# One convolution tap moved from TensorE to VectorE in the projection stage of an encoder layer, with gate features and convolutions placed anew among its tiles

## The diff under test

For the first seven blocks the convolution's last tap leaves TensorE: VectorE multiplies the shifted input by the tap's weight, adds the four-tap sum out of PSUM, and writes f32 to one of three buffers (`tap`, laid over `wo`), from which ScalarE takes Silu. The last block keeps five taps. From block 1 on the gate features go in twos ahead of the values in tiles 2 and 3, and the convolutions stand 0, 2, 3, 3. VectorE's part comes last in its tile.

```diff
@@ -179,6 +179,7 @@
                 qn = [sb(p1, "qn%d" % i, [128, 640], BF16) for i in range(3)]
                 q_st = [sb(p1, "q_st%d" % i, [128, 4, 512], BF16) for i in range(2)]
                 qk_st = [sb(p1, "qk_st%d" % i, [128, 512], BF16) for i in range(4)]
+                tap = [wo.bitcast(F32)[:, i, :] for i in range(3)]
                 so_st = [sb(p1, "so_st%d" % i, [128, 512], BF16) for i in range(4)]
                 v_st = [sb(p1, "v_st%d" % i, [128, 4, 4, 129], BF16) for i in range(2)]
                 wa = [raw[i][:].rearrange("p a b -> p (a b)")[:, 0:4096].rearrange("p (k n) -> p k n", k=8) for i in range(2)]
@@ -192,6 +193,8 @@
                 dve_r, dve_qn, pe_qkT, act_T = (sem(n) for n in ("dve_r", "dve_qn", "pe_qkT", "act_T"))
                 pe_fm, act_fm, pe_v, dve_v, pe_conv, act_conv = (sem(n) for n in ("pe_fm", "act_fm", "pe_v", "dve_v", "pe_conv", "act_conv"))
                 pool_edge, dve_dg, dve_ones = sem("pool_edge"), sem("dve_dg"), sem("dve_ones")
+                dve_conv = sem("dve_conv")
+                CF, NC = ((), (0, 1), (2, 3, 4), (5, 6, 7)), 8 * (NB - 1)
 
 
                 def conv_st(n):
@@ -206,13 +209,18 @@
                         if b < NB:
                             cv_order.append(("v", 4 * b + ti))
                         if b:
-                            cv_order += [("c", 8 * (b - 1) + f) for f in ((), (0, 1), (2, 3, 4, 5, 6), (7,))[ti]]
+                            cv_order += [("c", 8 * (b - 1) + f) for f in CF[ti]]
                 cv_place = {u: m for m, u in enumerate(cv_order)}
 
                 def wait_cv_free(m):
                     if m >= 2:
                         kind, i = cv_order[m - 2]
-                        pe.wait_ge(dve_v if kind == "v" else act_conv, i + 1)
+                        if kind == "v":
+                            pe.wait_ge(dve_v, i + 1)
+                        elif i < NC:
+                            pe.wait_ge(dve_conv, i + 1)
+                        else:
+                            pe.wait_ge(act_conv, i + 1)
 
                 def edges_done(b):
                     return 16 if b == NB - 1 else 2 * b + 3
@@ -239,6 +247,7 @@
 
                     def load_q(qb):
                         sp.wait_ge(pe_fm, 12 * NB)
+                        sp.wait_ge(pe_v, NT)
                         sp.wait_ge(q_out[0], 16)
                         sp.dma_start(out=q_t[qb % 2][:], in_=q_s[qb]).then_inc(q_in[qb % 2], 16)
 
@@ -316,6 +325,7 @@
                             pool.tensor_copy(old[:, :, 514:516], now[:, :, 2:4]).then_inc(pool_edge, 1)
                             if tb >= 2:
                                 pool.wait_ge(pe_conv, 8 * (tb - 1))
+                                pool.wait_ge(dve_conv, 8 * (tb - 1))
                             pool.tensor_copy(now[:, :, 0:2], old[:, :, 512:514]).then_inc(pool_edge, 1)
                             if tb == NB - 1:
                                 pool.memset(now[:, :, 514:516], 0.0).then_inc(pool_edge, 1)
@@ -383,8 +393,9 @@
                         if f == 0:
                             pe.wait_ge(pool_edge, edges_done(b))
                             pe.wait_ge(act_fm, 12 * b + 8)
-                        for k5 in range(5):
-                            mm = pe.matmul(ps[6 + m % 2][:, :], Dg[:, f, k5, :], raw[b % 2][:, f, k5:k5 + 512], start=(k5 == 0), stop=(k5 == 4))
+                        k0, k1 = (0, 4) if n < NC else (0, 5)
+                        for k5 in range(k0, k1):
+                            mm = pe.matmul(ps[6 + m % 2][:, :], Dg[:, f, k5, :], raw[b % 2][:, f, k5:k5 + 512], start=(k5 == k0), stop=(k5 == k1 - 1))
                         mm.then_inc(pe_conv, 1)
 
                     for tb in range(NB):
@@ -411,6 +422,9 @@
                                     pe.wait_ge(win_in[3], 16)
                                 for f in range(4):
                                     feature(tb, 4 * ti + f)
+                            if tb and ti >= 2:
+                                for f in range(4 + 2 * ti, 6 + 2 * ti):
+                                    feature(tb, f)
                             if p == 0:
                                 pe.wait_ge(win_in[2], 16)
                             values(p)
@@ -421,15 +435,13 @@
                             if tb:
                                 if tb == 1 and ti == 1:
                                     pe.wait_ge(dve_dg, 40)
-                                for f in ((), (0, 1), (2, 3, 4, 5, 6), (7,))[ti]:
+                                for f in CF[ti]:
                                     conv(8 * (tb - 1) + f)
-                            if ti == 3:
-                                if tb == 0:
-                                    pe.wait_ge(win_in[4], 16)
+                            if p == 3:
+                                pe.wait_ge(win_in[4], 16)
                                 for f in range(8, 12):
                                     feature(tb, f)
-                                if tb == 0:
-                                    turn_x(1, 3)
+                                turn_x(1, 3)
 
                     for f in range(4):
                         conv(8 * (NB - 1) + f)
@@ -458,12 +470,22 @@
 
                     def conv(n):
                         m = cv_place[("c", n)]
-                        act.wait_ge(pe_conv, n + 1)
+                        if n < NC:
+                            act.wait_ge(dve_conv, n + 1)
+                        else:
+                            act.wait_ge(pe_conv, n + 1)
                         if n == 8 * NB - 4:
                             act.wait_ge(v_out[0], 64 * (NB // 2))
                         elif 4 <= n < 8 * NB - 4:
                             act.wait_ge(qk_out[n % 4], 16 * (n // 4))
-                        act.activation(out=conv_st(n), in_=ps[6 + m % 2][:, :], func=AF.Silu, bias=convb[:, n % 8:n % 8 + 1]).then_inc(act_conv, 1)
+                        act.activation(out=conv_st(n), in_=tap[n % 3] if n < NC else ps[6 + m % 2][:, :], func=AF.Silu, bias=convb[:, n % 8:n % 8 + 1]).then_inc(act_conv, 1)
+
+                    def gate(n):
+                        o, tb = n % 12 - 8, n // 12
+                        act.wait_ge(pe_fm, n + 1)
+                        if tb:
+                            act.wait_ge(so_out[o], 16 * tb)
+                        act.activation(out=so_st[o][:], in_=ps[4 + n % 2][:, :], func=AF.Sigmoid).then_inc(act_fm, 1)
 
                     for tt in range(4):
                         square(tt)
@@ -487,11 +509,15 @@
                                         act.wait_ge(ada_mod, 4)
                                         if tb >= 2:
                                             act.wait_ge(pe_conv, 8 * (tb - 1))
+                                            act.wait_ge(dve_conv, 8 * (tb - 1))
                                     act.copy(out=raw[tb % 2][:, f, 2:514], in_=ps[4 + n % 2][:, :]).then_inc(act_fm, 1)
+                            if tb and ti >= 2:
+                                for f in range(4 + 2 * ti, 6 + 2 * ti):
+                                    gate(12 * tb + f)
                             if p >= 2:
                                 turned(p - 2)
                             if tb:
-                                for f in ((), (0, 1), (2, 3, 4, 5, 6), (7,))[ti]:
+                                for f in CF[ti]:
                                     conv(8 * (tb - 1) + f)
                             if p == 0:
                                 for i2 in range(4):
@@ -499,12 +525,9 @@
                             if tb + 2 < NB:
                                 for i2 in (((), (0,), (1, 2), (3,)) if tb else ((), (), (0, 1), (2, 3)))[ti]:
                                     square(4 * (tb + 2) + i2)
-                        for o in range(4):
-                            n = 12 * tb + 8 + o
-                            act.wait_ge(pe_fm, n + 1)
-                            if tb:
-                                act.wait_ge(so_out[o], 16 * tb)
-                            act.activation(out=so_st[o][:], in_=ps[4 + n % 2][:, :], func=AF.Sigmoid).then_inc(act_fm, 1)
+                        if tb == 0:
+                            for f in range(8, 12):
+                                gate(f)
                     for f in range(4):
                         conv(8 * (NB - 1) + f)
                     turned(NT - 2)
@@ -605,6 +628,15 @@
                             turned_x(tb + 1, ti if tb else ti - 1)
                         if p == 3:
                             turned_x(1, 3)
+                        if tb:
+                            for f in CF[ti]:
+                                n = 8 * (tb - 1) + f
+                                m = cv_place[("c", n)]
+                                dve.wait_ge(pe_conv, n + 1)
+                                if n >= 3:
+                                    dve.wait_ge(act_conv, n - 2)
```

(5 more changed lines are left out.)

## What the kernel has to compute

```python
h = modulate(rms_norm(x, norm_mix_g[l]), sh1, sc1)      # (4096, 1024) per core
proj = h @ w_in[l]
q_a, k_a, v_a, qk_m, v_m, o_m, gates = jnp.split(proj, splits, axis=-1)
...
def centred_depthwise_conv(x, w, b):                    # width 5, 1024 channels
    y = lax.conv_general_dilated(x, w[:, None, :].astype(x.dtype), window_strides=(1,),
                                 padding=[(2, 2)], dimension_numbers=('NWC', 'WIO', 'NWC'), feature_group_count=ch)
    return y + b.astype(x.dtype)
...
qk = jax.nn.silu(centred_depthwise_conv(qk_pre, conv_w, conv_b))
... h * jax.nn.sigmoid(o_pre)
```

## Where the time went without the edit

| | |
|---|---|
| median of 3 runs | 2534.2 us (2530.11, 2534.2, 2776.38) |
| profiled execution, device time | 2527.93 us |
| its span (slowest core, core 3) | 2526.3 us; the other cores from 2508.4 |
| granted TensorE clock, mean of a core | 0.977 to 0.982 |
| busy share PE, ACT, DVE, POOL | 90%, 54%, 43%, 22% |
| PE, DVE, ACT busy in 214 to 266 us | 50.96, 32.74, 26.00 of 52 us, clock 1.00 |

### Profiler output for the unedited kernel

How to read it: one execution, slowest core, us unless ns; L and a number is a source line. 1 busy time by engine, 2 the same in 40 slices (tenths; PEclk the granted TensorE clock), 3 DMA queues, 4 the chain that set the end, 5 groups by cost and what they waited for, 6 DMA issues and landing times.

```text
span 2526.3 us, 54028 instructions; the slowest of 8 cores (2508.4 to 2526.3 us)
## 1 busy us (share of the span) xinstructions
PE 2280.9 (90%) x19094; PEld 1173.7 (46%) x19094; DVE 1095.7 (43%) x2044; ACT 1365.5 (54%) x1739; POOL 560.8 (22%) x824
## 2 busy tenths in 40 slices
PE   3899999877879899978888979999999999999997
PEld 1444444444445555545555544444444444444443
DVE  1765665311246556646655532424242525251422
ACT  0345554699979899989999982122121212121210
POOL 1233332211125434434423310101010101010100
PEclk7899999999999999999999999999999999999999
DMA  9632231422476555364321274343435352525251
GB/s 168 139 96 82 89 107 43 118 52 50 80 82 144 109 125 115 85 105 123 80 79 56 75 157 135 112 146 121 140 119 151 108 162 102 174 100 172 81 153 42
DMA packets 137203, 276.37 MB, mean 109 GB/s; under 512 B 18672, under 2 KB 47600, under 8 KB 135024
## 3 DMA queue, kind: packets, MB, share of 16 engines
q1 hardware_dynamic: 116544, 218.27, 29.7%
q0 software_dynamic: 20400, 54.67, 12.5%
HBM read 253.56 MB, written 68.72 MB: 128 GB/s over the span
## 4 chain that ended last, share of the span: by engine, by line
PE 63%; ACT 22%; issue 7%; DVE 4%; DMA 3%; POOL 1%; ACTq 1%; DVEq 0%; SPq 0%; another core or an unknown queue 0%; POOLq 0%
ACT s_PT L1139 20%; PE psall L1510 12%; PE psall L1516 12%; PE psall L1483 10%; PE psall L369 5%; PE psall L966 5%; PE psall L985 4%; PE psall L387 2%; PE psall L1086 2%; PE psall L400 2%; PE psall L376 2%; DMA out<-s_x2b 2%; PE psall L1462 2%; DMA s_xt<-x 1%; PE psall L405 1%
## 5 line engine op out<-in xcount | busy, mean ns | idle before, releaser
L1139 ACT ACTIVATE s_PT<-psall 128x1024 bf16<-128x1024 f32 x1024 | 952.6, 1066 | 58.4 <-PE psall L966 52.8
L966 PE MATMUL psall<-s_q_t,s_KT 64*128 64x512 bf16 x2048 | 404.0, 388 | 116.9 <-ACT s_PT L1139 111.1
L985 PE MATMUL psall<-s_Vaug,s_PT 128*128 128x65 bf16 x8192 | 344.7, 195 | 20.0 <-issue 19.6
L1562 ACT ACTIVATE s_sg<-psall 128x512 f32<-128x512 f32 x176 | 105.0, 597 | 468.4 <-PE psall L1510 468.4
L985 PEld LDWEIGHTS psall<-s_Vaug,s_PT 128*128 128x128 bf16 x8192 | 282.1, 98 | 139.2 <-issue 139.1
L1510 PE MATMUL psall<-s_KT,s_wgt 128*128 128x512 bf16 x1408 | 334.3, 380 | 3.5 <-ACT s_KT L1549 2.6
L1516 PE MATMUL psall<-s_KT,s_wut 128*128 128x512 bf16 x1408 | 333.3, 380 | 0.0
L1630 DVE TENSOR_TENSOR s_hid<-s_sg,psall 128x512 bf16<-128x512 f32 x176 | 121.0, 688 | 455.3 <-PE psall L1516 455.3
L1483 PE MATMUL psall<-s_wdT,s_hid 128*128 128x512 bf16 x1408 | 309.7, 379 | 3.1 <-DVE s_x2b L1604 2.1
L966 PEld LDWEIGHTS psall<-s_q_t,s_KT 64*128 64x128 bf16 x2048 | 108.8, 93 | 256.1 <-issue 216.4
L1510 PEld LDWEIGHTS psall<-s_KT,s_wgt 128*128 128x128 bf16 x1408 | 138.0, 98 | 170.8 <-issue 5.9
(11 more groups left out here) (181 smaller groups left out, 2701.1 us busy)
## 6 DMA issues: line engine op xcount, KB each, us to landing
s_wgt<-wg_s SPq DMA_DIRECT2D x176, 256.0 KB, 2.7
s_wut<-wu_s SPq DMA_DIRECT2D x176, 256.0 KB, 2.7
s_xt<-x SPq DMA_DIRECT2D x36, 512.0 KB, 8.0
s_xt<-xa_s SPq DMA_DIRECT2D x26, 512.0 KB, 5.3
s_xt<-w_ada POOLq DMA_DIRECT2D x32, 256.0 KB, 5.7
s_QK<-qk_s SPq DMA_DIRECT2D x32, 256.0 KB, 5.7
out<-s_Osb POOLq DMA_DIRECT2D x16, 512.0 KB, 3.0
out<-s_x2b POOLq DMA_DIRECT2D x16, 512.0 KB, 3.0
```

The costliest lines, as they stand in the source:

```text
L966: mm = pe.matmul(ps[2 * sl + e][:, :], KT[hp:hp + 64, kt * 128:(kt + 1) * 128], q_t[qb % 2][hp:hp + 64, pr, :], start=True, stop=True)
L985: mm = pe.matmul(ps[4 + 2 * e][:, qs * 65:(qs + 1) * 65], PT[g % 6][:, e * 512 + qs * 128:e * 512 + (qs + 1) * 128], Vaug[:, kt, e, :], st ...
L1139: act.activation(out=PT[g % 6][:], in_=psall[:, sl * 1024:(sl + 1) * 1024], func=AF.Exp, scale=0.125).then_inc(act_exp, 1)
L1562: act.activation(out=sg[n % 2][:], in_=ps[2 * (j % 2)][:, :], func=AF.Silu).then_inc(act_sg, 1)
```

## A guess before measuring

TensorE was taken to bound stage 1, busy 51 of about 52 us a block. Two waits cost about 7 us a block against 3.0 gained: 4 net, 28 over seven blocks, giving 2560 us, range 2534 to 2582.

## Measured

New time over old: 1.0322, so slower.

The change makes the kernel slower: the ratio of the times is 1.0322, 95% interval 1.0287 to 1.0356. Undisturbed executions took 2608.7, 2611.1 and 2617.7 us, against 2529.0 to 2534.2 before. (The median of all, 2847.9 us, holds executions in which one die ran disturbed; they are left out of every comparison here.) The profiled execution took 2608.73 us; its slowest core, core 2, has a span of 2607.1 us.

What follows compares the result with a forecast made beforehand.

Steps and rivals of the forecast that it cites:

- The wait: Third convolution in tiles 2 and 3: TensorE waits 3.4 us for the bank VectorE frees; two waits cost about 7 us a block.
- the later values: Tiles 2 and 3: with two gate features ahead, the values end 7.8 us after the tile's start, where it was 4.4.
- 28 forecast: Stage 1: net loss of 4 us a block, 28 us over seven blocks, all on the path.
- The tenths by which the queries were to be held back: Next tile's queries: ScalarE's later Silu, with a table load more, and squares hold them back, some tenths in tile 3.
- Its clock is full: Stage 1: TensorE sets the pace, busy for 51 of about 52 us a block, and its clock is full.
- The gain of 3.0 us a block by TensorE alone: Stage 1 blocks: 1.8 us from 8 matmuls fewer, and over 1 us from small waits; 3.0 us gained a block.
- small waits thought to vanish: Convolutions and gate features: small waits of 5.1 and 3.7 us in all may go, over 1 us a block.
- The way to the other side: Stage 1: VectorE reaches its taps before TensorE needs the bank; 3.0 us a block gained, 2513 us; no separate chance given.

## Review

### Why the prediction was wrong

The main cause of the loss is that TensorE's third convolution in tiles 2 and 3 waits up to 3.4 us for its PSUM bank, 14 times in the kernel, until VectorE has added the first convolution's tap at the end of its tile, and that the granted clock of stage 1 falls with these waits from 1.00 to 0.83. On core 2 stage 1 grew by 96 us: 42 us are added idle time, 12 us are matmuls saved, and 66 us are matmuls that ran slower. The direction and the wait were forecast; the fall of the clock, the larger part of the loss, was not. The forecast was 2560 us with a range to 2582, and the kernel took 2608.7.

**The wait: right.** It was read as two waits of 3.4 us a block from the length of VectorE's chain from the value copy to the last eviction (4.9 us), one tap (0.69), and the later values. The trace shows 3.38 us for the first and 42.5 us for 14, 3.0 on average. That the waits outweigh the taps saved was right as well: on core 2 TensorE's idle time in stage 1 grew by 42 us (its projection, convolution and transpose groups together, 22.3 to 63.9), and 56 matmuls fewer at 0.22 us save 12, which is 29 us net against 28 forecast. That it agrees so closely is in part luck: the 14 waits are some 5 us shorter than forecast, and a wait for ScalarE in the last block, 3.8 us where it was 1.2, was not in the sum. The tenths by which the queries were to be held back did not show (one wait of 1.4 us after 110 us, before and after).

**"Its clock is full": the step that failed.** The forecast read the clock of before and let it stand for after, though it put pauses of over 3 us into a stage that had none above 1.4 after 110 us. The other 66 us of the 96 are matmuls that ran slower: the features' went from 171.9 to 192.7 us, the queries' from 62.1 to 79.6, the values' from 60.5 to 67.6, and the convolution's (252 recorded of 264) took 76.2 where they would have taken 62.5 (74.8 less 12.3). The kernel before with only two waits of about 4 us a block added, no tap moved, took 1.0462 (1.0432 to 1.0492) of before, and its stage 1 clock fell to 0.82 on one core and 0.91 on another. With VectorE doing the same adds on other data, so that TensorE never waits for it there, the clock stayed at 0.99 to 1.00 and the time was 1.003 (0.9994 to 1.0066). With the adds moved ahead of other work of VectorE, TensorE on core 2 waited for 47 us in all in place of 48, but in pieces of mostly 1.3 to 2.8 us in place of 2.9 and 3.4; its clock was 0.90 in place of 0.83, and the kernel took 25 us less. So the clock follows the waits, and neither VectorE's work nor the placement.

It falls in two ways. Behind most of the waits it is at 0.50, which is the lower level, 1.2 GHz, for some microseconds; in the kernel with waits only, a core with hardly any other loss shows about 26 us of it beside 65 us of waits. By the Trainium skill, "TensorE: Matmul & The Clock Gate", section "Why this matters for your kernels", idle gaps of TensorE between bursts drop it to the half rate; by that rule, the waits here cost more than their length, and the trace agrees with 0.50 directly behind the wait of 3.38 us. And it is at 0.81 for long stretches, 282 us on core 2, which is at most 54 us (282 x 0.19) and so the larger part. The Trainium skill, "TensorE: Matmul & The Clock Gate", section "Seeing it yourself", describes a third state of 13/16, a current limit that holds a whole die under dense matmuls on several of its cores. The level agrees (0.81), the occasion does not: before, core 2 ran dense matmuls beside seven like it at 1.00 for 377 us of stage 1, and with the two waits added core 0 spent 266 us at 0.81 and core 2 of the same die none. The measurement decides. How a wait brings this level on was not found. It appears in every kernel tried here with regular waits of 2.8 us and more, but neither on all its cores nor always for long (26 us on core 3 with the taps moved and the placement of before, where the waits reach 7.5 us), and not in the two whose regular waits are below 1.5.

How much the clock adds can be seen within one execution of the change, of 2611 us: cores 0, 1, 4 and 5, whose mean clock was 0.970 to 0.977, took 2553 to 2563 us, cores 6 and 7, at 0.963 and 0.966, took 2583 and 2576, and cores 2 and 3, at 0.949, took 2610 and 2602. In the profiled execution the clock from 110 to 550 us was 0.83 on cores 0 to 3, which ended stage 1 at 576 to 582 us, and 0.88 to 0.89 on cores 4 to 7, which ended it at 553 to 560. The metric is the slowest core, so the pair with the most time at 0.81 sets it. The range was drawn as if only the waits could err, and it had no case for the clock.

**The gain of 3.0 us a block by TensorE alone: right inside the change, wrong by itself.** Two thirds of it was taps, the rest small waits thought to vanish. In the change they did: the waits for value copies and for gate features, 3.9 and 3.7 us before, were 0 and 0.4 after. But when VectorE's hold on the bank was taken away, nothing was gained (1.003). The placement puts Sigmoid ahead of the convolutions, so ScalarE loads a table (1.28 us) before the Silu that frees the bank. TensorE waits for it about 1.2 us at each third convolution with five taps, and 1.4 us with four, where it is 24.2 us in all with the last block. The Trainium skill gives about 1283 ns for such a load ("ScalarE: Activation LUTs", section "What ACT_TABLE_LOAD costs"), and the trace has 1.28. In the change this wait lies under VectorE's longer one, which is why the net of 28 us came out nearly right all the same.

**The way to the other side** (VectorE reaches its taps in time, 2513 us) did not come about: even with VectorE fully out of the way the kernel does not get there. With its adds merely moved ahead of the scaling and the evictions, the waits at the convolution fell to 1.8 us (2.2 in the last block) but the next block's queries then waited up to 2.8 us for the evictions, and the kernel still took 1.0218 (1.0198 to 1.0239) of before.

What stays open: what sets the 0.81 level on one pair of cores and not on the other pair of the die, and whether a placement exists in which the moved tap gains at all. Neither was tried further.

### What to carry to other kernels

Moving work off the busiest engine is worth nothing if that engine's buffers are then freed through the tail of another in-order engine: follow each buffer to the instruction that frees it, and count what stands ahead of it there, table loads too. When a forecast puts pauses of several microseconds into a stage where TensorE ran without any, price its clock as well: here 42 us of added idle time brought 66 us of slower matmuls. And take each part of a change alone before judging it: here the taps alone cost about 3.6%, the placement alone 0.6%, and the two together 3.2%.

### What the runs showed of the hardware

- The granted clock has a level of 0.81 between the two of 1.2 and 2.4 GHz, at which the start of one 512-column matmul follows the other by 0.26 us in place of 0.22. It came and went for stretches of tens of microseconds, and not on all cores: 266 us on core 0 and none on core 2 of one execution.
- Waits of TensorE of 1.2 us, 14 times in stage 1, left the clock at 1.00; 14 of 1.4 us left it there too, but for about 3 us at 0.50 after one of them. Most waits of 2.8 to 5.2 us were followed by 0.50 (in the change on core 2, 12 of 14).
- On core 2, 48 us of waiting in stage 1 went with a clock of 0.83 where the pieces were mostly of 2.9 and 3.4 us, and 47 us with 0.90 where they were mostly of 1.3 to 2.8.
- VectorE's product and sum of a 128x512 tile out of PSUM into f32 takes 0.75 us alone and 1.40 us for two in a row. ScalarE's Silu of a 128x512 f32 tile takes 721 ns from SBUF and 687 ns from PSUM.
